# Eleven of a block's dot products multiplied on GpSimd and summed on ScalarE

**Profiler page.** The page is one execution under the profiler, slowest core; times in us unless marked ns, Lnnn a source line. Parts: engine busy times, 40 slices in busy tenths (PEclk is TensorE's granted clock), DMA queues, the critical chain, the costliest instruction groups (busy, mean ns, idle before and its releaser), DMA issues.

```text
span 2227.9 us, 31778 instructions
## 1 busy us (share of the span) xinstructions
PE 1667.0 (75%) x11247; PEld 710.9 (32%) x11247; DVE 1123.8 (50%) x2719; ACT 386.4 (17%) x819; POOL 1234.9 (55%) x1076
## 2 busy tenths in 40 slices
PE   7998898775889687889998877797656322325997
PEld 3455875430113343433334433331212100001221
DVE  2443888889416676391006676781000355552182
ACT  1223243320001122311213322311000000000110
POOL 0000264577777578566658887666333444474775
PEclk9999967898999888899999888899788655557998
DMA  5105685999999999999999999999999999999998
GB/s 231 32 22 189 211 307 194 334 390 395 392 410 385 389 358 399 386 344 399 399 398 393 397 399 399 400 378 377 402 402 401 408 404 404 404 404 398 410 409 344
DMA packets 258842, 785.19 MB, mean 352 GB/s; under 512 B 36713, under 2 KB 45570, under 8 KB 255218
## 3 DMA queue, kind: packets, MB, share of 16 engines
q0 software_dynamic: 150784, 547.43, 63.2%
q1 hardware_dynamic: 106730, 231.50, 27.8%
q10 hardware_dynamic: 1168, 4.23, 0.5%
HBM read 776.14 MB, written 6.89 MB: 351 GB/s over the span
## 4 chain that ended last, share of the span: by engine, by line
DMA 32%; PE 27%; SPq 15%; POOL 12%; issue 7%; DVE 6%; ACT 1%; POOLq 0%; DVEq 0%; ACTq 0%
DMA arena<-peer_v,idxT 14%; POOL arena L689 12%; DMA arena<-peer_u,eidx 10%; PE ps L1802 6%; SPq L606 6%; SPq L603 5%; PE ps L2118 5%; SPq L601 4%; DMA arena<-vn_pool 4%; PE ps L2180 3%; DMA arena<-kpe_pool 3%; PE ps L2045 3%; DVE arena L1560 2%; PE ps L1917 1%; PE ps L2034 1%
## 5 line engine op out<-in xcount | busy, mean ns | idle before, releaser
L689 POOL DMA_INDIRECT arena<-peer_u,eidx x512 | 662.6, 1294 | 599.4 <-PE ps L2034 258.4
L1560 DVE CUSTOM_DVE_ANT_0 arena<-arena 128x1024 f32<-128x1024 f32 x512 | 620.5, 1225 | 636.2 <-DMA arena<-peer_u,eidx 633.8
L689 POOL DMA_INDIRECT arena<-peer_v,idxT x512 | 519.2, 1014 | 363.8 <-PE ps L2118 248.3
L2118 PE MATMUL ps<-arena 128*32 128x512 f32 x2048 | 544.0, 632 | 88.3 <-DMA arena<-peer_v,idxT 86.0
L2180 PE MATMUL ps<-arena 128*128 128x512 f32 x512 | 293.4, 701 | 78.8 <-DMA arena<-kpe_pool 76.8
L2249 PE MATMUL ps<-arena 128*32 128x512 f32 x512 | 105.1, 892 | 264.5 <-DMA arena<-vn_pool 263.8
L1044 ACT ACTIVATE arena<-ps 128x512 f32<-128x512 f32 x256 | 152.8, 597 | 521.0 <-PE ps L2180 521.0
L2118 PEld LDWEIGHTS ps<-arena 128*32 128x32 f32 x2048 | 103.4, 112 | 401.4 <-DMA arena<-peer_v,idxT 319.5
L2180 PEld LDWEIGHTS ps<-arena 128*128 128x128 f32 x512 | 96.6, 210 | 205.0 <-issue 117.3
L1802 PE MATMUL ps<-arena 128*128 128x512 f32 (+1 forms) x320 | 140.3, 592 | 1.4 <-DVE arena L1208 1.4
L2249 PEld LDWEIGHTS ps<-arena 128*32 128x32 f32 x512 | 13.5, 129 | 293.8 <-DMA arena<-vn_pool 148.2
(11 more groups left out here) (335 smaller groups left out, 1555.8 us busy)
## 6 DMA issues: line engine op xcount, KB each, us to landing
arena<-kt_pool SPq DMA_DIRECT2D x256, 320.0 KB
arena<-vn_pool SPq DMA_DIRECT2D x256, 320.0 KB
arena<-w_q SPq DMA_DIRECT2D x16, 1024.0 KB, 20.4
arena<-w_in SPq DMA_DIRECT2D x8, 1236.0 KB, 12.5
arena<-w_o SPq DMA_DIRECT2D x16, 512.0 KB, 15.5
arena<-w_q SPq DMA_DIRECT2D x4, 2048.0 KB, 11.2
arena<-peer_u,eidx POOLq DMA_INDIRECT x512
arena<-peer_v,idxT POOLq DMA_INDIRECT x512, 9.7
```

The costliest lines, as they stand in the source:

```text
L689: pool.indirect_dma_start(place[PLACE[q]], None, table, bass.IndirectOffsetOnAxis(ap=index, axis=0)).then_inc(g[SIGNAL[q]], 16)
L1560: V_.tensor_tensor_reduce(rows, rows, x, 1.0, 0.0, ALU.mult, ALU.add, acc[:, k:k + 1]).then_inc(u_used, 1)
L2118: return T_.matmul(ps[32 * j:32 * j + 32, i, :], W32[:, j, c, :], place[PLACE[q]][:, 512 * i:512 * i + 512], start=(c == 0), stop=(c == 31 ...
```

**Timings so far.**

- Time, median of 3 runs: 2222.78 us (2222.13 to 2223.47)
- Profiled execution: time, span: 2229.66 us, 2227.9 us
- PE, VectorE (DVE), ScalarE (ACT), GpSimd (POOL) busy: 1667.0, 1123.8, 386.4, 1234.9 us
- VectorE's 512 dots (line 1560): 620.5 us, 1225 ns each
- GpSimd's 512 gathers of peer_u (line 689): 662.6 us, 1294 ns each
- Bytes moved, mean rate: 785.19 MB, 352 GB/s

**Task.**

```
expert = best 16 of each of 8 heads     # 128 slots per token
u   = peer_u[expert]                    # a row of 1024 per slot and token
act = gelu(einsum('thkd,td->thk', u, xb))
y   = einsum('thk,thkd->td', gate * act, peer_v[expert])
```

**Patch.** For rows 15, 21, ..., 75 of block 0 GpSimd multiplies the gathered row in place with the activations, five gathers after it issued that row's own gather. ScalarE then sums the product into the row's column of `acc`, at a fixed place in its attention steps (`SUMMED_AT`). VectorE skips these rows. The counts of the semaphores are moved to match; a place that held such a row comes free when ScalarE has summed it. The gathers and their order stay.

```diff
+POOL_ROWS = range(15, 76, 6)
+POOL_LATER = 5
+SUMMED_AT = {(2, 1): 15, (2, 4): 21, (2, 7): 27, (2, 10): 33, (2, 13): 39, (3, 0): 45, (3, 6): 51, (3, 8): 57,
+             (3, 10): 63, (3, 12): 69, (3, 14): 75}
...
+        row_product = selT_done
+        row_summed = s_gelu
...
                     kind, b, k = OF_ROW[before]
-                    if kind == "u" and b < NB:
-                        pool.wait_ge(u_used, P * b + k + 1)
+                    if kind == "u" and b == 0 and k in POOL_ROWS:
+                        pool.wait_ge(row_summed, POOL_ROWS.index(k) + 1)
+                    elif kind == "u" and b < NB:
+                        pool.wait_ge(u_used, u_count(b, k))
...
+            def multiply_row(k):
+
+                if k == POOL_ROWS[0]:
+                    pool.wait_ge(xn2_done, 1)
+                pool.wait_ge(g[SIGNAL[k]], LANDED[k])
+                nc.gpsimd.tensor_tensor(place[PLACE[k]], place[PLACE[k]], xn2[:, 0, :], ALU.mult).then_inc(row_product, 1)
...
                     gather(peer_u, eidx[:, k:k + 1], 2 * P * b + k)
+                    if b == 0 and k - POOL_LATER in POOL_ROWS:
+                        multiply_row(k - POOL_LATER)
...
+            def sum_row(k):
+                act.wait_ge(row_product, POOL_ROWS.index(k) + 1)
+                nc.scalar.activation(place[PLACE[k]], place[PLACE[k]], ACT.Copy,
+                                     accum_out=acc[:, k:k + 1]).then_inc(row_summed, 1)
...
                         copy_pT(b - 1, NG[b - 1] - 1)
+                    if (b, gi) in SUMMED_AT:
+                        sum_row(SUMMED_AT[b, gi])
...
-                act.wait_ge(u_used, P * (b + 1))
+                act.wait_ge(u_used, u_count(b, P - 1))
+                if b == 0:
+                    act.wait_ge(row_summed, len(POOL_ROWS))
                 nc.scalar.activation(acc[:, :], acc[:, :], ACT.Gelu).then_inc(gelu_done, 1)
...
+                    if b == 0 and k in POOL_ROWS:
+                        continue
                     q = 2 * P * b + k
                     dve.wait_ge(g[SIGNAL[q]], LANDED[q])
```

More of the change, by code:

```diff
@@ L420, in k_landed, with u_count @@
             return 16 + (128 * r if n < NU else 128 * (NU // KU) + 64 * (r - NU // KU))
+        def u_count(b, k):
+            return P * b + k + 1 - sum(1 for r in POOL_ROWS if b or r <= k)
         def gcol(i):
@@ L640, in _ @@
             sp.dma_start(wq_s[6], w_q[:, 6, :]).then_inc(swq_in, 16)
-            sp.wait_ge(u_used, P * NB)
+            sp.wait_ge(u_used, u_count(NB - 1, P - 1))
             sp.wait_ge(v_used, P * (NB - 1) + OLD_ROWS_END)
@@ L662, in free_place @@
                 elif before == "dots":
-                    pool.wait_ge(u_used, P)
+                    pool.wait_ge(u_used, u_count(0, P - 1))
+                    pool.wait_ge(row_product, len(POOL_ROWS))
                 elif before == "dots2":
-                    pool.wait_ge(u_used, 3 * P)
+                    pool.wait_ge(u_used, u_count(2, P - 1))
                 elif before == "dots3":
-                    pool.wait_ge(u_used, 4 * P)
+                    pool.wait_ge(u_used, u_count(3, P - 1))
                 elif before == "consts_s":
@@ L1768, in _ @@
             step(V_.memset(w8, 0.0))
-            dve.wait_ge(s_gelu, 1)
+            dve.wait_ge(s_gelu, len(POOL_ROWS) + 1)
             V_.tensor_tensor(w8[:, 0:64:9], acc[:, 0:BD], dsm[:, 56:64], ALU.mult).then_inc(s_w, 1)
@@ L2383, in spread_s @@
                 if k == 0:
-                    pe.wait_ge(selT_done, 1)
+                    pe.wait_ge(selT_done, len(POOL_ROWS) + 1)
                     pe.wait_ge(s_qr, 1)
```

**Forecast.** Before about 420 us memory does not hold the core, while TensorE and VectorE are nearly equally busy. Multiplies 10.8 less dots 2.4 less gather relief 2.5 gave about 6 us, 2229 us; predicted 2228 us, range 2216 to 2238.

**Outcome.** Run time went up by 0.57%.

The changed kernel took 2238.67 us, the median of seven runs (2228.80 to 2247.03); the kernel before took 2223.47 us, the median of seven. The ratio is 1.0057, with a 95% interval of 1.0034 to 1.0080: slower by about 13 us. The traced execution of after is one of its shorter ones (2232.24 us), and that of before (2229.66 us) is longer than every timed run listed with it. So the traces tell where time goes, and the ratios tell how much.

The account below looks back on a forecast made before the run.

Parts of the forecast that it names:

- block 3 as a place of loss: Late in block 3 VectorE already waits for gathered rows, 0.95 us before one dot; four added multiplies there cost 10.8 us.
- The queue: Eleven multiplies join GpSimd's in-order queue of gathers; four late in block 3 cost 10.8 us, with 2.5 us back.
- ScalarE waits for late products ahead of its exponentials: In the attention steps ScalarE waits for the products ahead of its next exponential, so the delay reaches TensorE.
- four multiplies late in block 3: Rows 57 to 75 fall where VectorE already waits for gathered rows: with 0.30 us of issue each, 10.8 us.
- 2.5 us of relief for the gathers: Beside VectorE's dots a gather takes up to 1.98 us instead of 0.94; fewer dots give some 2.5 us back.
- The multiply's own length: A 128x1024 multiply on GpSimd, with no row to show it, was taken as twice VectorE's 1.22 us dot, 2.4 us.
- Block 2's slack: In block 2 slack was let hide the rest of the added work; no loss was counted there.
- The dots saved: Of eleven 1.22 us dots taken off VectorE only two count, as TensorE is nearly as busy: 2.4 us won.
- rows 45 and 51: The two dots of block 0 that fall where VectorE alone does the work: 2.4 us won.
- One for one to the end: Time won or lost before about 420 us, where memory does not hold the core, moves the end almost one for one.

**Why the prediction was right about the direction and short on the size.**

Forecast was 2228 us, 6 us slower. Measured was 2238.67 us, a ratio of 1.0057 or about 13 us. That median is 0.67 us above the top of the range; by the ratio, on the 2222.78 us that the forecast started from, it is 2235.4 us, inside it. The direction was right, and so was block 3 as a place of loss. The main cause of the slowdown is the two-input multiply on GpSimd: without it, with ScalarE still summing the rows and VectorE still skipping them, the kernel took 2219.29 us against 2227.33 us before, 8.0 us faster, where the changed kernel on the same chip took 2236.74 us. The multiply costs 17.5 us on that chip and some 20 us by the runs below, in two ways.

- **The queue, forecast as 10.8 us less 2.5 us; some 11 us in a kernel that has little else.** The argument was that GpSimd issues in order, so that 2.4 us of multiply delays every later gather and ScalarE's sum. A one-input operation that held GpSimd for as long (28.0 us in eleven holds, against the multiplies' 26.6 us) stretched VectorE's dots by 3.7 us in all instead of 17.4 us. With it the kernel took 2227.46 us against 2224.48 us before, 3.0 us slower, where leaving the multiply out altogether was 8.0 us faster. That ScalarE waits for late products ahead of its exponentials, as forecast, is part of these 11 us: in that kernel's trace seven exponentials started 0.86 to 3.70 us after their maxima, 12.0 us in all. In the three traces of the changed kernel it was one, none and two. Doubling the one-input operation (5.65 to 6.94 us of hold) gave 2262.41 us against 2227.33 us, with waits of 6 us for single rows. That 10.8 and 11 agree is partly luck: the forecast put its sum on four multiplies late in block 3 and nothing on block 2, while between the traces without the multiply and with the equal hold block 3's steps grew by 8.0 us and block 2's by 2.8 us. The 2.5 us of relief for the gathers was not tried apart. The multiply's own length was estimated well: 2.4 us forecast, 2.36 us in most of its executions. The Trainium skill, GPSIMD Engine Reference, section "Elementwise — side-by-side cycle accounting", gave an estimate of 2.25 us by its 4497 ns for 2048 elements, which the trace bears out within 5%.

- **The shut-out, not forecast at all: some 6 to 9 us on top of an equal hold.** This is the step that failed. The prediction asked how VectorE's dots stretch GpSimd's gathers (0.94 to 1.98 us) and booked 2.5 us of relief; it did not turn the question round. In three traces of the changed kernel, each of the 26 dots that began between 0.62 us ahead of a multiply and the multiply's end ended 1.07 to 1.10 us after it, so that nearly all of its own 1.22 us lay behind the multiply; such dots took 2.01 to 4.07 us. Dots that had begun 0.69 us ahead or earlier kept 1.22 to 1.27 us, and then the multiply was the longer one: 2.51 to 2.74 us instead of 2.36 us. Even a VectorE product of 128x2 elements, 0.15 us without a multiply, took 2.90 us beside one. So a row taken off VectorE, worth 1.22 us, could cost the next dot up to 2.85 us. With the one-input operation of equal hold the kernel was 9.0 us faster than the changed kernel on the same chip, 0.35% or 7.8 us by the ratios, 1.0020 [0.9998, 1.0042] against 1.0055 [1.0036, 1.0074]. As the intervals overlap a little, the size is known only roughly. What the shut-out would cost with no hold of the queue was not run. The Trainium skill, SBUF — State Buffer, section "SBUF: two separate sides", says that a VectorE operation with two SBUF inputs and a GpSimd operation that reads SBUF exclude each other: the one that starts first has the ports they share for its whole length. For the two-input multiply the trace agrees, by the 1.09 us and by the multiplies that began during a dot. For the one-input operation it does not, since stretched dots ended 0.38 to 0.40 us before the end of the one of 864 columns, and 0.65 to 0.67 us before the end of the one of 1024.

- **Block 2's slack, forecast to hide the rest, did not.** Its sixteen steps took 47.7 us without the multiply, 50.5 us with the one-input operation of equal hold and 54.3 us in the changed kernel. Six of the eleven multiplies fall there or just behind. With only those six rows moved, the kernel was at 1.0016 [0.9999, 1.0033] of before, no gain where leaving out all multiplies gave one.

- **The dots saved, forecast as 2.4 us, measured as 8.0 us together with ScalarE's sums.** The forecast counted rows 45 and 51 alone, because TensorE paces the other steps. For block 2's later steps that holds. The row maxima of block 2 before:

```profile
327.78 0.56 DVE L1312 TENSOR_REDUCE nmx<-ps 128x1 f32<-128x384 f32 x1 [0.58 <-PE ps L1866]
331.20 0.56 DVE L1312 TENSOR_REDUCE nmx<-ps 128x1 f32<-128x384 f32 x1 [0.58 <-PE ps L1866]
334.63 0.56 DVE L1312 TENSOR_REDUCE nmx<-ps 128x1 f32<-128x384 f32 x1 [0.58 <-PE ps L1866]
```

  and with the dots taken off and no multiply:

```profile
326.33 0.56 DVE L1339 TENSOR_REDUCE nmx<-ps 128x1 f32<-128x384 f32 x1 [0.58 <-PE ps L1895]
329.75 0.56 DVE L1339 TENSOR_REDUCE nmx<-ps 128x1 f32<-128x384 f32 x1 [1.73 <-PE ps L1895]
333.18 0.56 DVE L1339 TENSOR_REDUCE nmx<-ps 128x1 f32<-128x384 f32 x1 [0.58 <-PE ps L1895]
```

  Both run at 3.43 us a step; the dot taken away has only lengthened VectorE's wait for TensorE from 0.58 to 1.73 us. Block 3's steps gained 3.4 us (68.5 to 65.1 us). Block 2's earlier steps are shorter as well, but there TensorE had another granted clock in the two traces, so how much of that comes from the dots stays open. The window of 290 to 320 us before (last three columns: granted clock, DMA share, GB/s):

```profile
290.00:320.00 30.00, 28.68 (x125) 22.10 (x125) 26.07 (x52) 14.21 (x43) 19.58 (x16) 0.61 0.79 265
```

  and without the multiply:

```profile
290.00:320.00 30.00, 26.57 (x136) 19.48 (x134) 25.28 (x52) 17.86 (x52) 20.50 (x19) 0.83 0.92 325
```

- **One for one to the end: right, to some 4 us.** The transfers' share is 1.00 from 420 to 500 us in the kernels before and after. The first gather of `peer_v` follows block 0's 128 rows in GpSimd's queue. Without the multiply it came 10.6 us earlier and the span was 8.3 us shorter; with two one-input operations in its place it came 38.8 us later and the span was 35.5 us longer. With the equal hold it came 0.3 us later and the span was 3.7 us shorter.

In short: -8 us for the dots, +11 us for the queue, +9 us for the shut-out, 12 us by medians, where 6 us had been summed. The three come from runs in two sets, each set against the kernel before on its own chip. They say what each step from kernel to kernel cost, not how the changed kernel's loss divides by cause: there VectorE's late maxima cover most of ScalarE's waits.

**What to carry to other kernels.**

Ahead of moving elementwise work to GpSimd, look at what else stands in its queue: where it issues the gathers that other engines wait for, arithmetic there delays the gathers behind it. In this kernel a two-input operation there also stopped VectorE's products of two SBUF inputs for its whole length, so it was worth little beside a stream of such instructions, however idle GpSimd looked. ScalarE's sums fitted in: with the rows off VectorE, summed on ScalarE and the product left out, the kernel was 8.0 us faster. That kernel computes another result and is no gain to keep; it shows that the price lay in the product.

**What the runs showed of the hardware.**

A one-input product with a constant (128x1024 f32) took GpSimd 2.79 to 3.01 us, longer than the two-input multiply's 2.36 us in most executions. VectorE's dots ran beside it: the stretched ones took 1.45 to 2.76 us and ended before it did. Beside the two-input multiply no dot that began during it finished before it ended. A VectorE product of 128x512 with one input in PSUM did: it kept its 1.29 us, 1.01 us ahead of the multiply's end in one trace. VectorE's row maxima, which read PSUM and have one input, kept their 0.54 to 0.69 us throughout. An indirect gather's issue took 0.93 to 1.25 us where no dot ran beside it (19 of block 0's gathers before) and up to 1.99 us where one did.
